# Two kinds of attention units in one loop of ticks, with half the score banks and one cache buffer for each kind

**Profiler page.** One profiled execution on the slowest core, in us unless ns is written; L12 is line 12 of the kernel. 1 busy time (PEld: TensorE's weight loads), 2 busy tenths in 40 slices (PEclk: granted clock), 3 DMA queues, 4 the chain that ended last, 5 costly groups with the idle time before them and its releaser, 6 DMA issues.

```text
span 2673.3 us, 44463 instructions
## 1 busy us (share of the span) xinstructions
PE 2562.1 (96%) x18370; PEld 2444.8 (91%) x18370; DVE 851.9 (32%) x1436; ACT 756.2 (28%) x897; POOL 808.6 (30%) x204
## 2 busy tenths in 40 slices
PE   7999999998889999999999999999889999999997
PEld 7999999985579999999999999999556799999997
DVE  3221223686652211223322022211553432202234
ACT  4221223212223221224422122411344332212232
POOL 3333334221013334333333333433000033333332
PEclk9999999988789999999999999999888899999999
DMA  4223223410112222212222221333331022222122
GB/s 145 80 78 103 79 69 105 88 64 32 50 50 88 94 71 87 86 67 79 99 79 79 97 92 65 101 111 108 127 105 64 16 88 79 79 94 79 63 87 75
DMA packets 67044, 220.63 MB, mean 83 GB/s; under 512 B 14022, under 2 KB 31302, under 8 KB 51338
## 3 DMA queue, kind: packets, MB, share of 16 engines
q1 hardware_dynamic: 56112, 202.84, 22.7%
q10 hardware_dynamic: 10842, 16.53, 2.2%
HBM read 208.02 MB, written 11.33 MB: 82 GB/s over the span
## 4 chain that ended last, share of the span: by engine, by line
issue 54%; PE 31%; POOL 11%; DVE 2%; ACT 1%; POOLq 0%; DMA 0%; DVEq 0%; ACTq 0%
PE ps L512 26%; POOL wl L473 11%; PE ps L880 2%; PE ps L824 1%; PE ps L923 1%; PE ps L859 1%; DVE tiny L1865 1%; PE ps L781 0%; PE ps L849 0%; DVE stk L1955 0%; ACT stk L1324 0%; DVE rows L1859 0%; POOLq L469 0%; ACT soft L1317 0%; PE ps L885 0%
## 5 line engine op out<-in xcount | busy, mean ns | idle before, releaser
L473 POOL TENSOR_TENSOR wl<-raw,wr 128x2048 fp32r<-128x2048 f32 (+2 forms) x200 | 808.4, 4042 | 1839.4 <-ACT wr L979 1839.4
L512 PE MATMUL ps<-xr,wr 128*128 128x256 f32 (+1 forms) x2304 | 500.7, 299 | 24.0 <-POOL wl L473 20.0
L512 PE MATMUL ps<-xl,wr 128*128 128x256 f32 (+1 forms) x2304 | 497.8, 298 | 0.0
L512 PE MATMUL ps<-xr,wl 128*128 128x256 f32 (+1 forms) x2304 | 497.0, 298 | 0.0
L979 ACT ACTIVATE wr<-raw 128x2048 fp32r<-128x2048 f32 (+1 forms) x200 | 351.5, 1758 | 372.1 <-PE ps L512 298.9
L512 PEld LDWEIGHTS ps<-xr,wr 128*128 128x128 f32 x2304 | 391.4, 191 | 27.1 <-issue 19.9
L512 PEld LDWEIGHTS ps<-xl,wr 128*128 128x128 f32 x2304 | 392.2, 191 | 0.0
L512 PEld LDWEIGHTS ps<-xr,wl 128*128 128x128 f32 x2304 | 391.5, 191 | 0.0
L512 PE MATMUL ps<-x2r,wr 128*128 128x256 f32 (+1 forms) x1664 | 354.7, 294 | 0.9 <-POOL wl L473 0.9
L512 PE MATMUL ps<-x2l,wr 128*128 128x256 f32 (+1 forms) x1664 | 353.5, 293 | 0.0
L512 PE MATMUL ps<-x2r,wl 128*128 128x256 f32 (+1 forms) x1664 | 353.4, 293 | 0.0
(11 more groups left out here) (311 smaller groups left out, 1944.3 us busy)
## 6 DMA issues: line engine op xcount, KB each, us to landing
raw<-in_up SPq DMA_DIRECT2D x88, 1024.0 KB, 4.8
raw<-in_down SPq DMA_DIRECT2D x32, 768.0 KB, 4.2
raw<-in_mixin SPq DMA_DIRECT2D x24, 1024.0 KB, 4.9
raw<-in_down SPq DMA_DIRECT2D x32, 640.0 KB, 3.8
raw<-in_ple SPq DMA_DIRECT2D x16, 640.0 KB, 3.8
raw<-in_mixout SPq DMA_DIRECT2D x8, 1024.0 KB, 5.0
kc<-in_kc SPq DMA_DIRECT2D x32, 256.0 KB, 3.4
vc<-in_vc SPq DMA_DIRECT2D x32, 256.0 KB, 3.4
```

What stands on the lines that cost most here:

```text
L473: e.tensor_tensor(wl[s][:, 0:p.width], raw[s][:, 0:p.width], wr[s][:, 0:p.width].bitcast(F32), ALU.subtract).then_inc(S(f"w_split{s}"), 1)
L512: mm = e.matmul(piece(u, hf), w_[:, a:b], x_[:, x0:x1], start=k == 0 and n_ == 0, stop=k == kn_ - 1 and n_ == 2)
```

**Timings so far.**

- median of three runs: 2673.66 us (2672.12 to 2687.46)
- profiled execution: 2675.04 us
- span of the profile: 2673.3 us
- mean granted TensorE clock, whole span: 0.963
- TensorE busy in the span: 2562.1 us (96%)
- first attention scores start: 1892.8 us
- output projection of layer 2 starts: 2124.3 us

**Reference program.**

```python
def odd_mixer(hn, past, W, j, layer):
    cq, ck, cv, sq, sk, sv = split(hn @ W['od_w_in'][j])
    oc = diff_attention(cq, ck, cv, ...)     # 4 heads, T5 relative bias
    os_ = stick_breaking(sq, sk, sv, ...)    # 8 heads x 64
    oc = oc * rsqrt(mean(oc * oc, -1) + 1e-6) * head_g * (1 - lam_init)
    mix = concatenate([oc, os_], -1) @ W['od_w_out'][j]

def diff_attention(q, k, v, q_pos, k_pos, rel_bias, lam):
    def probs(qh, kh):
        s = qh @ kh.T * DH_C ** -0.5 + bias
        return softmax(where(mask, s, NEG_INF))
    a = probs(q[..., :64], k[..., :64]) - lam * probs(q[..., 64:], k[..., 64:])
    return a @ v

def stick_breaking(q, k, v, q_pos, k_pos):
    z = q @ k.T * 64 ** -0.5                  # mask: key before query
    log_keep = where(mask, log_sigmoid(-z), 0.0)
    after = cumsum(log_keep, reverse=True) - log_keep
    return where(mask, exp(log_sigmoid(z) + after), 0.0) @ v
```

**Change tried.** The differential and the stick-breaking units now alternate: in each tick one of either, the stick unit one tick behind. Differential units use banks 0 and 1, stick units banks 2 and 3 for scores and also for suffix sums; bank 4 takes the turned probabilities, 5 and 6 the outputs, 7 both kinds' sample outputs and the norm's sums. Buffers of rows go from four to three, of softplus from two to one, and each kind has its own single buffer of cached keys and values. Sample values of the differential kind are computed with the cached values as the stationary side, so the result needs no turning. The head norm is cut into seven parts, the last of which runs inside the output projection, whose order of accumulation becomes 4, 0, 5, 1, 6, 2, 7, 3. Rounding for the projection is cut by head and by prompt or samples.

```diff
...
-    soft1 = [sb(f"soft{q}", [P, 2, SEQ], at=z) for q in range(2)]
-    stk = [nc.alloc_sbuf_tensor_at(f"stk{q}", [P, 2, SEQ], F32,
-                                   offset=(STRIP_AT, TG_AT)[q // 2] + q % 2 * 2 * SEQ * 4) for q in range(4)]
-    assert 4 * SEQ <= 4 * T
+    soft1 = sb("soft1", [P, 2, SEQ], at=z)
+    stk = [sb("stk0", [P, 2, SEQ], at=z),
+           nc.alloc_sbuf_tensor_at("stk1", [P, 2, SEQ], F32, offset=TG_AT + 3 * ROW),
+           nc.alloc_sbuf_tensor_at("stk2", [P, 2, SEQ], F32, offset=W_AT[1] + 6 * ROW)]
...
-    MAPS = [(hh, i) for hh in range(HEADS) for i in (0, SAMPLES, 1, 2, 3)]
+    MAPS = [(hh, i) for hh in range(HEADS) for i in (SAMPLES, 3, 2, 1, 0)]
...
-    def score_bank(u, c):
-        return 2 * (u % 2) + c
-    def out_bank(u):
-        hh, i = MAPS[u]
-        return 6 + (hh + (i == SAMPLES)) % 2
...
-    TICKS = range(N, N + N1 + 5)
-    OC_AT, OC_COLS = (6, 7, 11, 12, 16, 17), 3 * P
+    LAG = 1
+    TICKS = range(N + LAG + 1)
+    OC = [(10, 0, 0, 256), (11, 0, 256, 512), (15, 1, 0, 256), (16, 1, 256, 512), (20, HEADS, 0, 256),
...
+    def oc_ps(r):
+        _, hh, a, b = OC[r]
+        if r == 6:
+            return ps[:, TURN, 0:b - a]
+        return ps[:, SAMPLE_OUT, 0:b - a] if r == 5 else ps[:, SAMPLE_OUT, 192:192 + b - a]
...
+    MIX = [(8, 1, 0), (12, 0, 0), (13, 1, 1), (17, 0, 1), (18, 1, 2), (20, 1, HEADS), (21, 0, HEADS),
+           (22, 0, 2), (22, 1, 3), (22, 0, 3)]
+    MIX_K = [4, 0, 5, 1, 6, 2, 7, 3]
+    def mix_part(buf, n):
+        _, kind, hh = MIX[n]
+        return buf[kind][:, hh, 0:SEQ] if hh < HEADS else buf[kind][:, :, SEQ:T]
...
+        def load_keys(kind, pair):
             for b in range(2):
                 for g in range(NPG):
...
+                    e.dma_start(kc[kind][:, b, :, g, :],
+                                A[f"kc{kind}"][bass.ds(page(pair, b, g), 1)].rearrange("a p h s -> p (a h) s")
+                                ).then_inc(S(f"keys_loaded{kind}"), 16)
+        def load_values(kind, pair):
+            for b in range(2):
+                for g in range(NPG):
+                    e.dma_start(vc[kind][:, b, g, :],
+                                A[f"vc{kind}"][bass.ds(page(pair, b, g), 1)].rearrange("a s d -> (a s) d")
+                                ).then_inc(S(f"values_loaded{kind}"), 16)
...
-                if job < PAIRS + 2:
-                    e.wait_ge(S("values_done"), SAMPLE_AT[job - 2] + 1)
-                else:
-                    e.wait_ge(S("stick_values"), STICK_AT[job - 2 - PAIRS] + 1)
-                load_cache(job)
+            load_keys(1, 0)
+            load_values(1, 0)
+            for pair in range(1, PAIRS):
+                e.wait_ge(S("scores"), softmaxes(SAMPLE_AT[pair - 1] + 1))
+                load_keys(0, pair)
+                e.wait_ge(S("stick_scores"), STICK_AT[pair - 1] + 1)
+                load_keys(1, pair)
+                e.wait_ge(S("values_done"), SAMPLE_AT[pair - 1] + 1)
+                load_values(0, pair)
+                e.wait_ge(S("stick_values"), STICK_AT[pair - 1] + 1)
+                load_values(1, pair)
             with e.Fori(1, p.nb // 2) as i:
...
-        def gemm(name, rhs, ready, after=None, norm=None):
+        def gemm(name, rhs, ready, after=None, norm=None, steps=None, inside=None):
...
+                        for n_k, k in enumerate(steps or range(kn_)):
+                            if first and norm is not None and (t, n_k) == norm_at:
                                 norm_sum(norm)
-                            need = ready(tile, k) if s == 0 else None
+                            if first and inside and (t, n_k) in inside:
+                                inside[t, n_k]()
+                            need = ready(tile, n_k) if s == 0 else None
...
-            if u >= 2:
-                e.wait_ge(S("biased"), softmaxes(u - 1))
+            if u:
+                e.wait_ge(S("biased"), softmaxes(u))
...
-                    e.matmul(ps[:, score_bank(u, c), 0:w], oq[0][r, hh, i * P:(i + 1) * P], ok[0][r, hh, 0:w],
+                    e.matmul(ps[:, c, 0:w], oq[0][r, hh, i * P:(i + 1) * P], ok[0][r, hh, 0:w],
                              start=True, stop=True).then_inc(S("scores"), 1)
...
             hh, i = MAPS[u]
-            bank, rt = out_bank(u), rowsT[u % 4]
+            rt = rowsT[u % 3]
             e.wait_ge(S("probsT_copied"), u + 1)
             if i < SAMPLES:
...
             else:
-                e.wait_ge(S(f"values_loaded{hh % 2}"), 16 * 2 * NPG * (hh // 2 + 1))
+                e.wait_ge(S("values_loaded0"), 16 * 2 * NPG * (hh + 1))
...
-                        mm = e.matmul(ps[b * 32:(b + 1) * 32, bank, :], rt[0:r, o:o + 32],
-                                      vc[hh % 2][:, b, g, :] if g < NPG else ov[0][0:SMP, ST - 1, :],
...
+                    e.wait_ge(S("oc_root"), 2 * read - 1)
+                at = DIFF_SAMPLE.start
+                for h_ in range(HEADS):
+                    own = rt[0:SMP, NPG * 64:(NPG + 1) * 64].rearrange("p (b h x) -> p h b x", b=2, h=HEADS)[:, h_]
+                    e.matmul(ps[:, SAMPLE_OUT, at + h_ * 16:at + (h_ + 1) * 16], ov[0][0:SMP, ST - 1, h_ * P:(h_ + 1) * P],
+                             own, start=h_ == 0, stop=False)
+                for g in range(NPG):
+                    for h_ in range(HEADS):
+                        for b in range(2):
+                            o, q = at + h_ * 16 + b * TB, g * 64 + b * 32 + h_ * TB
+                            mm = e.matmul(ps[:, SAMPLE_OUT, o:o + TB], vc[0][:, b, g, h_ * P:(h_ + 1) * P],
+                                          rt[:, q:q + TB], start=False,
+                                          stop=(g, h_, b) == (NPG - 1, HEADS - 1, 1))
             mm.then_inc(S("values_done"), 1)
...
-            if v == 0:
-                e.wait_ge(S("biased"), softmaxes(N))
+            w = width1(v)
+            if v:
+                e.wait_ge(S("stick_masked"), v)
             if v >= 2:
-                e.wait_ge(S("stick_masked"), v - 1)
+                e.wait_ge(S("stick_added"), v - 1)
             if i < SAMPLES:
                 for c in range(2):
                     r = slice(64 * c, 64 * c + 64)
-                    mm = e.matmul(ps[:, s + c, 0:w], ok[1][r, hh, i * P:(i + 1) * P], oq[1][r, hh, i * P:SEQ],
+                    mm = e.matmul(ps[:, 2 + c, 0:w], ok[1][r, hh, i * P:(i + 1) * P], oq[1][r, hh, i * P:SEQ],
                                   start=True, stop=True)
...
         def stick_sums(v):
             hh, i = UNITS[v]
-            s, w = 4, width1(v)
+            w = width1(v)
             e.wait_ge(S("stick_logs"), v + 1)
-            if v == 0:
-                e.wait_ge(S("probsT_copied"), N)
-            else:
-                e.wait_ge(S("stick_added"), v)
+            e.wait_ge(S("stick_masked"), min(v + 2, N1))
             if i < SAMPLES:
                 for j in range(i, TM):
                     o, at = (j - i) * P, STICK_COLS[j]
                     for c in range(2):
-                        mm = e.matmul(ps[:, s + c, o:w], C("after" if j == i else "later"),
+                        mm = e.matmul(ps[:, 2 + c, o:w], C("after" if j == i else "later"),
                                       stick[hh % 2][:, c, at:at + w - o], start=j == i, stop=j == TM - 1)
             else:
...
+        def oc_sum(r):
+            t = OC[r][0]
+            e.wait_ge(S("oc_sq"), r + 1)
+            e.wait_ge(S("sample_copied"), sum(1 for u in SAMPLE_AT if u + 3 < t))
+            e.wait_ge(S("stick_sample_copied"), sum(1 for v in STICK_AT if v + LAG + 2 < t))
+            if r:
+                e.wait_ge(S("oc_root"), 2 * r - 1)
+            if r == len(OC) - 1:
+                e.wait_ge(S("probsT_copied"), N)
+            e.matmul(oc_ps(r), ones[:], oc_buf(r), start=True, stop=True).then_inc(S("oc_ss"), 1)
+        diff_scores(0)
+        for tick in TICKS:
+            k = tick - LAG
             if 0 <= k < N1:
                 stick_scores(k)
+            if 0 <= tick - 2 < N:
+                turn_rows(tick - 2)
+            if 0 <= tick - 3 < N:
+                diff_values(tick - 3)
+            if 0 <= k - 1 < N1:
+                stick_sums(k - 1)
+            for r, oc in enumerate(OC):
+                if oc[0] == tick:
+                    oc_sum(r)
+            if tick + 1 < N:
+                diff_scores(tick + 1)
             if 0 <= k - 2 < N1:
-                stick_sums(k - 2)
-            if 0 <= k - 3 < N1:
-                stick_values(k - 3)
-            if k in OC_AT:
-                r = OC_AT.index(k)
-                e.wait_ge(S("oc_sq"), r + 1)
-                e.wait_ge(S("stick_sample_copied"), sum(1 for v in STICK_AT if v + 3 <= k))
-                if r:
-                    e.wait_ge(S("oc_root"), 2 * r - 1)
-                e.matmul(oc_ps, ones[:], sq[:, 0:OC_COLS], start=True, stop=True).then_inc(S("oc_ss"), 1)
-        e.wait_ge(S("stick_weights"), N1)
```

(223 more changed lines are left out.)

233 lines of the change are left out of this document (79 added, 154 removed).

**Predicted.** With the units alternating, TensorE was taken as the attention's only limit. 33 us spare, less 10 remaining, plus 5 and 3, gave about 31 us, and the clock another 6: 2637 us, range 2614 to 2666.

**Effect.** The edit hardly moved the run time (-0.47%).

The changed kernel takes 2663.95 us (median of 10 runs) against 2674.76 us of the kernel before in the same comparison: a ratio of 0.9953, with a 95% interval of 0.9937 to 0.997. That is 10.8 us less, where 37 us had been forecast.

A forecast was written before the change was run, and what follows sets the result against it.

The forecast's parts named there:

- idle time of TensorE in the attention: Second layer's attention: the other kind's vector work covers TensorE's spare 21.1 and 11.5 us; 33 spare, some 10 remaining.
- sample values: Differential sample outputs: turning disappears (5.1 us), and 20 small products per pair cost about the 5 us of before.
- higher clock: Attention: fewer holes lift TensorE's granted clock a little above 0.82, worth another 6 us.
- tail and output projection: End of the attention: the tail, now partly inside the projection, is worth 2 or 3 us.
- The strongest way to the other side: Attention: shared banks put scores, mask, sums and add in series, 11 us for each of 22 ticks, 242 us; time 2681 us.

**Why the prediction had the direction right and the size wrong.**

The time was forecast at 2637 us and came out at 2663.95 us, 10.8 us faster than before in place of 37.

**The main cause of the small gain.** TensorE's work did not get cheaper, and two parts of the change pull against each other. Alternating the two kinds of units is worth 27.7 us by the medians: with the old sample products put back into the changed kernel it took 2658.57 us against 2686.25 us of the kernel before. (In the traces the attention and the projection together went from 285.8 to 268.1 us, 17.7 us.) The new form of the differential sample values gives part of that back, 12.2 us by the medians (the changed kernel took 2670.81 us beside it) and 4.7 us in the attention of the two traces; with four runs of one and ten of the other, whose ranges overlap, this size is loose. Put into the kernel before alone, the new form made that kernel 0.95% slower, clear of noise (2709.5 us against 2683.62 us), with the clock of the attention at 0.74 in place of 0.82. These products load 128x128 weights for 8 columns each, and TensorE's granted clock falls to its lower level behind them or stays there.

The forecast and the two traces of the first comparison, term by term, in us (a plus is time saved):

| | forecast | traces |
|---|---|---|
| idle time of TensorE in the attention | +23 | +17.4 |
| its busy time there: sample values +5, higher clock +6 | +11 | -1.4 |
| tail and output projection | +3 | -4.9 |
| sum | +37 | +11.1 |

**Right in kind: idle time of TensorE is what alternation fills.** The forecast counted 33 us of idle time in the attention and left 10. The trace has 32.9 us before and 15.5 us after, so 17.4 of the 23 us came. The Trainium skill, Perfetto Trace Analysis, section Optimization Strategy, advises interleaving regimes whose most contended engine differs; the 27.7 us of alternation agree.

**Wrong: the sample values' term, the step that failed.** It was put at 5 us saved: the turning gone, and the new products at the cost of the old. By the rate that it named, that of the stick kind's sample products, it does not come out: a product is two instructions here, and 20 products at 18.9 us / 128 an instruction are 5.9 us a pair, against 19.8 / 4 = 5.0 us of the old ones. In the changed kernel the new products took 25.6 us in place of 24.9 us for old products and turning. And the count took the clock as given. The old products' 19.8 us were measured largely at the lower clock, behind waits of TensorE. At full clock in an alternating loop a group of the old form with its turning takes 1.91 + 1.05 + 1.06 = 4.0 us, one of the new form 3.74 + 1.06 = 4.8 us, and only the new one has a fall of the clock behind it. Taken whole, the term was a loss of 12 us by the medians, 5 us by the traces, in place of a gain of 5. In that comparison the changed kernel gained 15.4 us, and these 17 (or 10) us are the largest single part of the 22 that were missing.

**Wrong: fewer holes raise the clock.** 6 us were forecast for it. The clock fell instead, from 0.82 to 0.80, although the holes halved. TensorE's busy time multiplied by the mean clock, a rough measure of its work in us at full speed, moves little from kernel to kernel: 203.1 x 0.82 = 167 us before, 204.5 x 0.80 = 164 us changed, 231.2 x 0.74 = 171 us with the new sample values alone, 196.6 x 0.81 = 159 us with alternation and the old ones, 188.9 x 0.87 = 164 us with all small sample products widened to 64 columns. So the new form adds some 4 us of work, and the rest of what it costs is the clock. With the wider products, which leave out the cached part of the sample outputs, the changed kernel took 2656.26 us, a ratio to the kernel before of 0.9895 in place of 0.9953 or 0.9945. The stick kind's sample products, which the change did not touch, pull the clock down as well: widened in the kernel before, they gave 12 us, with the stick part at 0.91 in place of 0.82.

The Trainium skill, TensorE: Matmul & The Clock Gate, Part 1, has the array's clock at one of two levels by how busy the array has lately been; the trace agrees on the two levels, 1.00 (2.4 GHz) and 0.50 (1.2 GHz), and shows the fall with the engine's busy time at 3.00 of 3.00 us, so the profile's busy time doesn't tell it.

**Wrong: the tail.** It was put at 2 or 3 us saved. The projection became 4.9 us longer: the last stick values (1.1 us) and the norm's sum (1.0 us) run inside it, and it waits 2.1 us for rounded parts. No run isolated it; part of the 16.0 us that the attention lost is this work moved.

**The strongest way to the other side** was the shared pair of banks at 11 us a tick. It did not come: that wait is 8.6 us in four places. But it isn't harmless: one more VectorE copy in that circle (about 15 us of VectorE time) made the ratio 1.0043, some 26 us more than the changed kernel. In its profiled run the attention was 32.6 us longer, 8.5 us of it idle time of TensorE and 24.1 us busy time at a clock of 0.72. Why these holes pull the clock down so far stays open.

**What to carry to other kernels.**

Where two stages have different limits, alternate their units: the idle time of the common engine is what can be had, and here 17 of the 23 us counted on came. Sum TensorE's work as busy time times granted clock, and then ask what each product does to the clock. Where one side of a product is small, try it as the stationary one, so that many columns stream, even if the result must be turned afterwards; here the other choice cost 0.95% by itself. Change the form of a product in a run of its own, since a form that is neutral by busy time can cost a percent.

**What the runs showed that was not expected.**

- Products of 128x128 weights and 8 columns: a group of 32 instructions takes 3.74 us at full clock and 6.99 us at half. A group of 16 score instructions (128x64 weights, 256 columns) takes 1.95 and 3.52 to 3.68 us.
- 64 columns per weight load in place of 8 or 16 cost almost nothing: the group of 32 takes 3.79 us at full clock. TensorE's busy time in the attention fell from 204.5 to 188.9 us.
- About 9 us of added holes in a dense loop came with 24 us of added busy time, at a clock of 0.72 in place of 0.80.
